# Delta stage of a hybrid decoder step: slab results evacuated and signalled bank by bank, the scan step put first at a slab change, and the next head's weight split moved from doubling round 3 to rounds 10 and 12

## The edit

- `conv_in_ready` counts four steps a slab. `evacuate` makes one instruction of 364 columns for each of banks 0 and 1 and signals each; bank 2 with the batch part is the third step, the tail copies the fourth. The z slab is three instructions instead of one. The copy of the convolution's state comes ahead of the wait for the slab's products.
- At slabs 1 to 3 of a window PE waits for the weights, does the scan step, and then `first_products`: the three terms of k-chunk 0 bank by bank, each bank behind its own signal. Before, the three banks stood inside each term.
- `delta_pre_tensor` does the nine beta broadcasts (banks 3 to 5) ahead of the wait, and the nine others bank by bank behind it.
- `hi_slab` of the next head moves from round 3 to round 10, `lo_slab` from round 3 to round 12.

```
-    a_ev = Steps(nc, "conv_in_ready", 2)
+    a_ev = Steps(nc, "conv_in_ready", 4)
...
     def delta_pre_tensor(pe, h):
         pe.wait_ge(d_hs.sem, d_hs.at(h))
-        pe.wait_ge(a_ev.sem, a_ev.at(4 * h + 3))
+        for u in range(U):
+            nc.tensor.matmul(PS[:, 3 + u // 3, cols(u % 3)], HS[:, 1, u:u + 1].to_broadcast([P, P]), IDENT[:, :],
+                             start=True, stop=True)
         for G in range(NG):
+            pe.wait_ge(a_ev.sem, a_ev.at(4 * h + 3, G + 1 + G // 2))
             for x in range(3):
                 u = 3 * G + x
-                nc.tensor.matmul(PS[:, G, cols(x)], HS[:, 2, u:u + 1].to_broadcast([P, P]), IDENT[:, :],
-                                 start=True, stop=True)
-                mm = nc.tensor.matmul(PS[:, 3 + G, cols(x)], HS[:, 1, u:u + 1].to_broadcast([P, P]), IDENT[:, :],
+                mm = nc.tensor.matmul(PS[:, G, cols(x)], HS[:, 2, u:u + 1].to_broadcast([P, P]), IDENT[:, :],
                                       start=True, stop=True)
             mm.then_inc(d_pg.sem, 1)
...
+    def first_products(pe, n):
+
+        for b in range(3):
+            pe.wait_ge(a_ev.sem, a_ev.at(n.n, b + 1) - 4)
+            for t, (w, x) in enumerate(((WH, XH), (WH, XL), (WL, XH))):
+                nc.tensor.matmul(PS[:, b, 0:GRP], w[n.slot][:, 0, :], x[:, 0, b * GRP:(b + 1) * GRP],
+                                 start=t == 0, stop=False)
...
-                else:
-                    pe.wait_ge(a_ev.sem, a_ev.at(n.n, 0) - 1)
...
-                if g is not None:
+                if g is not None and s > 0 and k == 0:
+                    first_products(pe, n)
+                elif g is not None:
                     mm = slab_products(n, 0, XH, XL, [k], KC)
...
-            if r == 3:
+            if r == 10:
                 hi_slab(act, slab)
...
-            if r == 3:
+            if r == 12:
                 lo_slab(dve, slab)
...
     def evacuate(dve, g, s):
 
         n = in_slab(g, s).n
-        dve.wait_ge(w_used.sem, w_used.at(n))
         if s == 3:
             dve.wait_ge(o_mu.sem, o_mu.at(g - 1))
-            nc.vector.tensor_tensor(grouped(ZS[:, :]), banks(0), grouped(RSTD[:, :]), ALU.mult).then_inc(a_ev.sem, 2)
+            dve.wait_ge(w_used.sem, w_used.at(n))
+            for b in range(3):
+                c = slice(b * GRP, (b + 1) * GRP)
+                nc.vector.tensor_tensor(ZS[:, c], PS[:, b, 0:GRP], RSTD[:, c], ALU.mult).then_inc(a_ev.sem, 1 + b // 2)
             return
...
         nc.vector.tensor_copy(q[:, :, 0:o], SCT[:, s, ds(g, 1), :, :].rearrange("p a b w -> p (a b) w"))
-        nc.vector.tensor_tensor(p[:, o:o + 2 * GRP].rearrange("p (g c) -> p g c", g=2), PS[:, 0:2, 0:GRP],
-                                RSTD[:, 0:2 * GRP].rearrange("p (g c) -> p g c", g=2), ALU.mult)
+        dve.wait_ge(w_used.sem, w_used.at(n))
+        for b in range(2):
+            nc.vector.tensor_tensor(p[:, o + b * GRP:o + (b + 1) * GRP], PS[:, b, 0:GRP], RSTD[:, b * GRP:(b + 1) * GRP],
+                                    ALU.mult).then_inc(a_ev.sem, 1)
```

More of the change, by code:

```diff
@@ L1155, in evacuate @@
                                 RSTD[:, SEQ:T].rearrange("p (b q) -> p b q", b=NB), ALU.mult).then_inc(a_ev.sem, 1)
-        dve.wait_ge(a_ev.sem, a_ev.at(n, 1))
+        dve.wait_ge(a_ev.sem, a_ev.at(n, 3))
         if s == 0:
```

## The program it belongs to

```
def delta_mixer(x, s0, conv_buf, w_in, conv_w, ...):
    proj = x @ w_in                                  # q, k, v (3072 columns), z (1024), b, a
    qkv, conv_new = causal_conv(proj[..., :A_CONV_W], conv_buf, conv_w)   # 4 taps
    qkv = jax.nn.silu(qkv)
    ...
    q = l2norm(q) * A_DK ** -0.5; k = l2norm(k)
    beta = jax.nn.sigmoid(b); g = -exp(a_log) * softplus(a + dt_bias)
    o, s_fin = gated_delta_rule(q, k, v, g, beta, s0, chunk)
    o = rmsnorm(o, o_norm) * jax.nn.silu(z)
    y = o.reshape(bsz, length, A_V_W) @ w_out

def gated_delta_rule(q, k, v, g, beta, s0, chunk):
    ...
    sol = triangular_solve(I + strict_lower(decay * k k^T) * beta, [beta*exp(cg)*k, beta*v])
    def step(s, xs):                                 # a scan over the chunks
        u = u_c - w_c @ s
        o = q_c @ s + a_c @ u
        s = s * e_c + k_c^T @ u
```

## The kernel as it stood

| | |
|---|---|
| median of three runs | 3755.71 us (3750.36 to 3763.46) |
| profiled execution, own time | 3742.12 us |
| its span | 3740.3 us |
| mean granted PE clock | 0.956 of 2.4 GHz |
| PE busy | 3403.3 us (91%) |
| VectorE, ScalarE, GpSimd busy | 1520.0 (41%), 1073.2 (29%), 708.3 (19%) |
| Delta stage with its first window | about 80 to 1190 us of the span |

### Its profile

The page is one execution under the profiler, slowest core; times in us unless marked ns, Lnnn a source line. Parts: engine busy times, 40 slices in busy tenths (PEclk is TensorE's granted clock), DMA queues, the critical chain, the costliest instruction groups (busy, mean ns, idle before and its releaser), DMA issues. The chain is left out here.

```text
span 3740.3 us, 60603 instructions
## 1 busy us (share of the span) xinstructions
PE 3403.3 (91%) x24063; PEld 3227.9 (86%) x24063; DVE 1520.0 (41%) x2276; ACT 1073.2 (29%) x1895; POOL 708.3 (19%) x453
## 2 busy tenths in 40 slices
PE   5888888889888999999999888889998999999998
PEld 5787778778777999999999777777878999999998
DVE  2544554454455422222224444434446522222223
ACT  2332333333332211111113444434444221111111
POOL 1202211220221321111112211111110321111110
PEclk7998999989998999999999999999999999999999
DMA  2010100101001111111111211111111111111111
GB/s 88 19 30 19 36 19 25 30 25 29 20 24 35 45 46 46 46 41 45 46 46 40 66 49 49 50 53 44 42 49 40 45 46 46 46 46 40 46 46 65
DMA packets 254695, 155.84 MB, mean 42 GB/s; under 512 B 9520, under 2 KB 251714, under 8 KB 254402
## 3 DMA queue, kind: packets, MB, share of 16 engines
q1 hardware_dynamic: 254426, 151.91, 13.8%
HBM read 133.46 MB, written 18.42 MB: 41 GB/s over the span
## 5 line engine op out<-in xcount | busy, mean ns | idle before, releaser
L212 PE MATMUL ps<-x_hi,w_hi 128*128 128x364 f32 x2880 | 691.7, 349 | 29.9 <-DVE conv_in_sample L1154 17.5
L212 PE MATMUL ps<-x_hi,w_lo 128*128 128x364 f32 x2880 | 643.4, 332 | 3.0 <-issue 3.0
L212 PE MATMUL ps<-x_lo,w_hi 128*128 128x364 f32 x2880 | 639.9, 331 | 0.4 <-issue 0.4
L212 PEld LDWEIGHTS ps<-x_hi,w_hi 128*128 128x128 f32 x2880 | 501.5, 191 | 68.3 <-issue 22.5
L212 PEld LDWEIGHTS ps<-x_hi,w_lo 128*128 128x128 f32 x2880 | 506.7, 190 | 3.2 <-issue 3.2
L202 DVE TENSOR_TENSOR w_lo<-w_raw,w_hi 128x1024 fp32r<-128x1024 f32 x200 | 302.5, 1513 | 504.7 <-ACT w_hi L198 504.6
L212 PEld LDWEIGHTS ps<-x_lo,w_hi 128*128 128x128 f32 x2880 | 505.6, 190 | 0.7 <-issue 0.7
L198 ACT ACTIVATE w_hi<-w_raw 128x1024 fp32r<-128x1024 f32 x200 | 211.7, 1059 | 811.4 <-PE ps L212 593.8
L192 POOL TENSOR_TENSOR w_raw<-w_raw,params 128x1024 f32<-128x1024 f32 x120 | 234.2, 1952 | 954.0 <-DMA w_raw<-in_w_in_a 472.1
L1607 DVE TENSOR_TENSOR acc<-ps,acc 128x1092 f32<-128x1092 f32 x128 | 165.6, 1294 | 434.2 <-PE ps L212 434.2
L212 PE MATMUL ps<-hidden_hi,w_lo 128*128 128x364 f32 x1536 | 338.2, 328 | 0.0
(11 more groups left out here) (328 smaller groups left out, 4738.1 us busy)
## 6 DMA issues: line engine op xcount, KB each, us to landing
w_raw<-in_w_up SPq DMA_DIRECT2D x64, 512.0 KB, 3.9
w_raw<-in_w_down SPq DMA_DIRECT2D x64, 512.0 KB, 3.4
w_raw<-in_w_in_a SPq DMA_DIRECT2D x32, 512.0 KB, 4.2
w_raw<-in_w_kv SPq DMA_DIRECT2D x16, 512.0 KB, 4.0
cache_pages<-in_cache_k SPq DMA_DIRECT2D x128, 64.0 KB, 1.9
cache_pages<-in_cache_v SPq DMA_DIRECT2D x128, 64.0 KB, 1.9
x_in<-in_x_prompt SPq DMA_DIRECT2D x8, 512.0 KB, 3.9
state_sample<-in_state_delta SPq DMA_DIRECT2D x8, 512.0 KB, 4.0
```

Source lines behind the costliest of these rows:

```text
L212: mm = nc.tensor.matmul(PS[:, bank + g, 0:GRP], wt, x[:, k, g * GRP:(g + 1) * GRP], start=(k == 0 and t == 0), stop=(k == chunks - 1 and t ...
```

## On the chip

The kernel now needs 1.7% less time.

| | us |
|---|---|
| changed kernel, median of 4 runs | 3694.4 (3684.5 to 3698.8) |
| before, beside it, median of 4 | 3755.0 (3750.4 to 3763.5) |
| ratio | 0.983, 95% interval 0.981 to 0.986 |
| profiled execution, before and after | 3742.1 and 3693.2 |

The kernel became 60.6 us faster; 3690 was forecast. The two profiled executions differ by only 48.9, because the one of before (3742.1) is shorter than all four timed runs. The two traces account for those 48.9.

What follows compares the result with a forecast made beforehand. PE was taken as busy nearly throughout, the rest of the Delta stage being PE's waits. Savings of 23.7 + 10.0 + 20.0 + 10.1 + 2.2 = 66 us take 3755.7 to 3690; range 3665 to 3723.

Steps and rivals of the forecast that it cites:

- Term 1: Levels: with the split at rounds 10 and 12 `w_lo` takes 1.22 us, each head 21.2; saves 23.7 us.
- Term 2: Slab 0 to slab 1, seven windows: scan step first, PE's idle falls from 1.70 to 0.27; saves 10.0 us.
- Term 3: Slab 1 to slab 2, seven windows: the wait goes and most of the clock returns; saves 20 us, bounds 12 and 32.
- Term 4: Slab 2 to slab 3 and the first window's three changes: idle 0.74 instead of 1.75; saves 10.1 us.
- Term 5: Slab 3 to next head, beta broadcasts first: zero in loop heads, 0.75 each in heads 0, 1, 7; saves 2.2 us.
- Term 6: 40 added DVE instructions: the split z evacuation ends 0.1 us later, nothing on the path.
- Instruction fetch: Rival, chance 0.13: PE's code fetch queues behind the loads in loop heads, levels 24.5; saves 46 us, 3710.
- The clock isn't given back: Rival, chance 0.15: at slab 1 to slab 2 only 12 us are saved; 58 us in all, 3698.
- The wait moves: Rival, chance 0.06: u copy and squares waits depend on the evacuation, gains at slab changes vanish; 26 us, 3730.

Runs made afterwards that it cites:

- experiments 6 and 10: The changed kernel unaltered, timed again beside the kernel before: 3682.0 us (ratio 0.979) and 3682.2 us (ratio 0.979).
- Kernel 12: Changed kernel with the broadcasts interleaved as before and one wait for all banks ahead of the first products: 3697.1 us, ratio 0.983.
- kernel 4: Changed kernel with `first_products` ahead of the scan step at slabs 1 and 2: 3703.1 us, ratio 0.985.
- experiment 3: Changed kernel with only the 18 broadcasts interleaved again behind one wait for the whole z evacuation: 3670.5 us, ratio 0.977.
- 5: Changed kernel plus 24 matmuls that nobody reads in the last window: 3675.1 us, ratio 0.978.
- kernel 11: Changed kernel with only the order of the 18 broadcasts undone, run a second time: 3675.9 us, ratio 0.977.
- 9: Changed kernel with the broadcasts interleaved as before, `hi_slab` at round 5 and `lo_slab` at round 7: 3702.3 us, ratio 0.983.

## Looking back

### Why the prediction was right, and where it was not

**The total** came out within 5 us of the forecast, but from terms that erred in both directions: 63.7 us up to the last window against 66, by other shares, and a loss behind it that no term had. Some of the closeness is luck of the sample: in two later comparisons the same kernels stood 81.0 and 82.3 us apart (experiments 6 and 10), and the medians of all runs here (33 and 13) are 3762.3 and 3684.5, 78 us apart.

**Term 1, the levels: right in mechanism, too large in what is kept.** 18.3 came instead of 23.7. `w_lo` is undisturbed everywhere, but PE is at half clock for 2.7 to 5.5 us in each head's levels and a head takes 21.9, not 21.2. In five heads half clock then covers the `w_t` products: 4.64 us instead of 3.01 in head 1, 7.3 over all heads. Those products took 24.0 in both profiles with the split at round 3, and 25.5 to 33.5 in all twelve with it later. Levels and `w_t` together gave 10.9 in this profile, 15.0 and 9.0 in two more of the same kernel. The step that failed was to price the levels alone, with head 6's clock. Why the half clock moves into the `w_t` products is not shown.

**Term 2: close.** 7.9 instead of 10.0. The first bank is ready as worked out (its evacuation takes 532 ns, 530 was estimated). The wait at the change fell to 0.18, better than the 0.27 worked out. But the scan step, now early, waits for the state (4.4 us in 12 waits instead of 3.2 in 6), and PE is busy 1.5 us longer in these seven stretches: that is the difference. Kernel 12 puts the signal bank by bank at 4.0 of the 7.9; the rest is the scan step's place.

**Term 3: too small.** 32.8 instead of 20, just beyond its upper bound. I allowed one fall of the clock a head for the 16 matmuls of 8 columns; there is none in the loop heads:

```profile
588.41 0.33 PE L838 MATMUL ps<-inverse_t,v_scaled 128*128 128x64 f32 x2
588.58 1.90 PE L840 MATMUL ps<-w_t,state_sample 128*128 128x8 f32 x16
```

In the earlier trace rows the same 16 took 3.53 behind a gap of 1.78. Kernel 12, in which one wait for all banks stands behind these matmuls and is covered by them, stays at full clock too. So the first group alone does not bring the clock down; with the gap of 1.78 in front it did, in six heads of seven. That isn't the whole of it: in kernel 4 the clock fell with the two narrow groups side by side and waits of only 0.63 and 0.44, and in six of the seven kernels with the old order one to four heads still have 2.0 to 2.7 us of half clock late in this stretch. By the rule of the Trainium skill ("TensorE: Matmul & The Clock Gate", the table of practical rules), which asks only for longer gaps than this one to be avoided, this term would have been 12; the measurement decides against it here.

**Term 4: right, and more behind it.** The waits fell from 1.79 to 0.63. The stretch from the squares to slab 3's end fell by 2.2 in a loop head, since the half clock in it (2.0 to 2.3 us) went too: 14.1, and 1.9 more up to the first window's end, so 16.0 instead of 10.1.

**Term 5: right at the start, wrong behind it.** 2.2 was forecast; the medians say that the order costs 6 to 9. The starts were as worked out: the jump takes 4.8 in the median and up to 5.1, no loop head gains, and in heads 0, 1 and 7 the transposes start 6.9 to 7.2 us behind the slab's end instead of 7.6 to 7.8, 1.9 us in all. What failed is that I moved a wait and did not ask what the clock makes of it. PE, head 7, changed kernel:

```profile
999.37 2.17 PE L710 MATMUL ps<-ident,head_scalars 128*128 128x128 f32 x18
1001.38 2.17 PE L716 MATMUL ps<-ident,head_scalars 128*128 128x128 f32 x18
1006.71 0.45 PE L724 MATMUL ps<-ident,k_t 128*128 128x128 f32 x1 [3.16 <-DVE k_beta_t L1062]
```

and with the old order (experiment 3):

```profile
989.09 0.46 PE L713 MATMUL ps<-ident,head_scalars 128*128 128x128 f32 x2 [1.68 <-DVE z_silu L1151]
...
995.33 0.30 PE L723 MATMUL ps<-ident,k_t 128*128 128x128 f32 x1 [1.98 <-DVE k_beta_t L1061]
```

Two waits of 1.68 and 1.98 with 18 broadcasts between them have become one of 3.16. Behind it the transposes run at half clock: the stage takes 11.7 to 12.1 in head 7 in all five profiles with the new order, and 10.4 to 10.5 in all nine with the old. A wait moved to where it joins another is not hidden. But this only eats up the gain: from the slab's end to the level inputs the five profiles with the new order take 151.4 us in the mean, and the seven with the old order and the new evacuation 152.4. The 6 to 9 us must lie elsewhere. The levels with the `w_t` products take 204.9 against 202.1 (five kernels each, with `lo_slab` at round 12), and the last window, without extra matmuls, was long in 3 of 4 against 3 of 6. That fits chance of the clock as well as a cost of the order, and the runs don't settle it.

**Term 6: right.** The z evacuation in three pieces ends some 0.15 us later (with the old order PE waits 1.68 for it in head 0, instead of 1.53; 0.1 was estimated); nothing else of the 40 added instructions shows on the path.

**What no term had: the last window.** In the 14 profiles it takes 43.4 to 43.7 us or 54.4 to 54.7, nothing between. Without the extra matmuls it was long in 7 of 12, in all three of the changed kernel, and in six of those seven PE was at half clock in the 10 us before it; kernel 4 had such a fall and a short window, kernel 11 a long window and no such fall. So a fall ahead makes it likely and does not settle it. That the low clock holds itself up there is shown by 5 only in part: both windows with extra matmuls were short.

**Rivals.** *Instruction fetch* did not happen in the loop heads at rounds 10 and 12 (their issue waits in the levels are at most 1.2; the 1.7 is head 0's), and 9 shows how near it was. *The clock isn't given back* was wrong at slab 1 to 2 and right elsewhere, in places that it did not name. *The wait moves*: u and squares waits stayed at 7.9 and went from 7.1 to 9.8, 2.7 us of it.

**The best kernel** by median is the changed one with the old order of broadcasts: 0.977 of before in both comparisons, 3675 us. The extra matmuls add nothing measurable to it (3675.5), nor does `hi_slab` at round 3 (3673.6).

**Open.** What sets the clock back in single heads, when the same code in the next head is spared; and the 13.5 us by which the rest of the program, the same in all kernels, varies between profiles (2581.9 to 2595.4).

### What to carry to other kernels

- Price a shortened stretch together with the next one: the half clock that was in it can turn up a few microseconds later and take back a part of the gain (here 7 of 18 us).
- Let narrow matmuls follow full-width work without a wait, and keep full-width work between two groups of them; and don't merge two short waits into a long one in front of a dense group.
- A split or copy that frees a buffer also sends a load. Place it by what that load will collide with, such as PE's next piece of code, not only by what the copy itself disturbs.

### What was unexpected of the hardware

- A window with the same 126 matmul records took 43.7 or 54.7 us, by 17.9 or 48.1 us at half clock. With 24 additional matmuls it took 43.4 in both profiles.
- One VectorE subtraction of 128x1024 took 1.22 us alone, 1.92 when it began during GpSimd's weight scaling and up to 6.16 beside GpSimd's masks and scaling. Or it took 1.2 to 1.7 beside the masks, and one of those took 1.6 us instead of 0.6.
- PE stood still 2.50 us with all its inputs ready, when a 16 KB fetch on the instruction queue fell behind a 512 KB load issued 3.5 us earlier; so it did in six heads of six.
- Single comparisons with 4 runs a side put two kernels 24 us apart that 13 and 9 runs put 9 apart: the chance of the clock is as large as the effects under study.
